# Recurrent mixer: block inverses turned by 128x128 transposes, products between a head layout and a chunk layout

### Which function is being tuned?

```python
def wkv_scan(r, w, k, v, kk, a, s0, reverse):
    xs = tuple(jnp.swapaxes(t, 0, 1) for t in (r, w, k, v, kk, a))

    def step(s, inp):
        r_t, w_t, k_t, v_t, kk_t, a_t = inp
        sa = jnp.einsum("bhvk,bhk->bhv", s, kk_t)
        s = (s * w_t[:, :, None, :] - sa[..., None] * (kk_t * a_t)[:, :, None, :]
             + v_t[..., None] * k_t[:, :, None, :])
        return s, jnp.einsum("bhvk,bhk->bhv", s, r_t)

    s_fin, o = lax.scan(step, s0, xs, reverse=reverse)
    return jnp.swapaxes(o, 0, 1), s_fin
```

### What does the change do?

From the second level on, the two kinds of product no longer keep the layout. The turn of a tile is two 128x128 transposes, one for each direction, instead of eight 64x64 matmuls; since such a transpose also exchanges what is on the partition halves and what is in the column blocks, the turned inverse has heads on the partition halves and chunks in the columns. The x product then reads chunks on the partition halves and writes heads there, into two PSUM banks a tile; the w product goes back. The masking and the adding on VectorE read two banks in one instruction. The score matrix gets the unit diagonal, and so does the last mask, so that the last step is a copy instead of an add. The first level is as before.

```diff
@@ -1939,6 +1939,29 @@
                             mm = nc.tensor.matmul(bank[HALVES[cp], q * C:(q + 1) * C], src[HALVES[cp], q, :], R.ident[HALVES[cp], HALVES[cp]], start=True, stop=True)
                     return mm
 
+                def pairs_turned(bank, src):
+                    for d in range(2):
+                        mm = nc.tensor.transpose(bank[:, d * P:(d + 1) * P], src[:, 2 * d:2 * d + 2, :].rearrange("p q n -> p (q n)"), R.ident[:, :])
+                    return mm
+
+                def to_heads(t, left, right):
+
+                    for d in range(2):
+                        for h in range(2):
+                            for cp in range(2):
+                                mm = nc.tensor.matmul(B[2 * t + cp][HALVES[h], d * C:(d + 1) * C], left[HALVES[cp], 2 * d + h, :],
+                                                      right[HALVES[cp], 2 * d + h, :], start=True, stop=True)
+                    return mm
+
+                def to_chunks(t, left, right):
+
+                    for d in range(2):
+                        for cp in range(2):
+                            for h in range(2):
+                                mm = nc.tensor.matmul(B[2 * t + h][HALVES[cp], P + d * C:P + (d + 1) * C], left[HALVES[h], 2 * d + cp, :],
+                                                      right[HALVES[h], 2 * d + cp, :], start=True, stop=True)
+                    return mm
+
                 def blocks_times(bank, left, right):
                     for q in range(4):
                         for cp in range(2):
@@ -1950,7 +1973,8 @@
                     for l in range(NL):
                         for t in tiles:
                             pe.wait_ge(act_done, act_at(f"tr{l - 1}_{t}.{j}" if l else f"t0_{t}.{j}"))
-                            blocks_times(B[t], AT[:, t], T[:, t]).then_inc(pe_done, pe_inc(f"x{l}_{t}.{j}"))
+                            mm = to_heads(t, AT[:, t], T[:, t]) if l else blocks_times(B[t], AT[:, t], T[:, t])
+                            mm.then_inc(pe_done, pe_inc(f"x{l}_{t}.{j}"))
                         if more and l == 0:
                             pe.wait_ge(up_in, 48 * j + 96)
                             pe.wait_ge(dve_done, dve_at(f"bonus.{j}"))
@@ -1967,7 +1991,8 @@
                             if l == 0:
                                 pe.wait_ge(act_done, act_at(f"tm{(1, 0, 2)[t]}{'bba'[t]}.{j}"))
                             left, right = (TI, XM) if l < NL - 1 else (XM, TI)
-                            blocks_times(B[3 + t], left[:, t], right[:, t]).then_inc(pe_done, pe_inc(f"w{l}_{t}.{j}"))
+                            mm = to_chunks(t, left[:, t], right[:, t]) if l else blocks_times(B[3 + t], left[:, t], right[:, t])
+                            mm.then_inc(pe_done, pe_inc(f"w{l}_{t}.{j}"))
                         if more and l == 0:
                             pe.wait_ge(act_done, act_at(f"th0.{j + 1}"))
                             lora("rate0", j + 1)
@@ -1976,7 +2001,7 @@
                         if l < NL - 1:
                             for t in tiles:
                                 pe.wait_ge(dve_done, dve_at(f"up{l}_{t}.{j}"))
-                                blocks_turned(B[t], T[:, t]).then_inc(pe_done, pe_inc(f"tr{l}_{t}.{j}"))
+                                pairs_turned(B[2 * t], T[:, t]).then_inc(pe_done, pe_inc(f"tr{l}_{t}.{j}"))
 
                 def products(j):
                     for t in tiles:
@@ -2196,7 +2221,7 @@
                     for l in range(NL - 1):
                         for t in tiles:
                             act.wait_ge(pe_done, pe_at(f"tr{l}_{t}.{j}"))
-                            nc.scalar.activation(TI[:, t, :, :], four(B[t][:, 0:256]), ACT.Copy).then_inc(act_done, act_inc(f"tr{l}_{t}.{j}"))
+                            nc.scalar.activation(TI[:, t, :, :], four(B[2 * t][:, 0:256]), ACT.Copy).then_inc(act_done, act_inc(f"tr{l}_{t}.{j}"))
                         if more and l == 0:
                             rate(j + 1)
                         if l == 1 and j:
@@ -2371,15 +2396,17 @@
                     i.then_inc(dve_done, dve_inc(f"p{t}.{j}"))
 
                 by_d = lambda ap: ap.rearrange("p (d h) n -> p d h n", d=2)
+                by_side = lambda ap: ap.rearrange("p (d s) n -> p s d n", d=2)
+                both_banks = lambda t, at: R.PS[:, 2 * t:2 * t + 2, at:at + P].rearrange("p s (d n) -> p s d n", d=2)
                 level_mask = lambda i: merge[:, :, i, :].unsqueeze(2).broadcast_to([P, 2, 2, C])
 
                 def first_inverse(t, j):
                     masked(t, j)
                     dve.wait_ge(dve_done, dve_at(f"p{t}.{j}"))
-                    v.tensor_tensor(by_d(XM[:, t, :, :]), by_d(AT[:, t, :, :]), level_mask(0), ALU.mult).then_inc(dve_done, dve_inc(f"m{t}.{j}"))
+                    v.tensor_tensor(AT[:, t, :, :], AT[:, t, :, :], eye[:, :].unsqueeze(1).broadcast_to([P, 4, C]), ALU.add)\
+                        .then_inc(dve_done, dve_inc(f"m{t}.{j}"))
                     dve.wait_ge(dve_done, dve_at(f"m{t}.{j}"))
-                    v.tensor_tensor(TI[:, t, :, :], XM[:, t, :, :], eye[:, :].unsqueeze(1).broadcast_to([P, 4, C]), ALU.add)\
-                        .then_inc(dve_done, dve_inc(f"ti{t}.{j}"))
+                    v.tensor_tensor(by_d(TI[:, t, :, :]), by_d(AT[:, t, :, :]), level_mask(0), ALU.mult).then_inc(dve_done, dve_inc(f"ti{t}.{j}"))
 
                 def rest_masked(j):
                     first_inverse(1, j)
@@ -2442,13 +2469,22 @@
                     for l in range(NL):
                         for t in tiles:
                             dve.wait_ge(pe_done, pe_at(f"x{l}_{t}.{j}"))
-                            v.tensor_tensor(by_d(XM[:, t, :, :]), by_d(four(B[t][:, 0:256])), level_mask(1 + l), ALU.mult).then_inc(dve_done, dve_inc(f"xm{l}_{t}.{j}"))
+                            if l == 0:
+                                i = v.tensor_tensor(by_d(XM[:, t, :, :]), by_d(four(B[t][:, 0:256])), level_mask(1), ALU.mult)
+                            else:
+                                i = v.tensor_tensor(by_side(XM[:, t, :, :]), both_banks(t, 0), merge[:, :, 1 + l, :].unsqueeze(1).broadcast_to([P, 2, 2, C]), ALU.mult)
+                            i.then_inc(dve_done, dve_inc(f"xm{l}_{t}.{j}"))
                         if more:
                             in_level(l, "xm", j + 1)
                         for t in tiles:
                             dve.wait_ge(pe_done, pe_at(f"w{l}_{t}.{j}"))
-                            dst = T if l < NL - 1 else TI
-                            v.tensor_tensor(dst[:, t, :, :], dst[:, t, :, :], four(B[3 + t][:, 0:256]), ALU.add).then_inc(dve_done, dve_inc(f"up{l}_{t}.{j}"))
+                            if l == 0:
+                                i = v.tensor_tensor(T[:, t, :, :], T[:, t, :, :], four(B[3 + t][:, 0:256]), ALU.add)
+                            elif l < NL - 1:
+                                i = v.tensor_tensor(by_side(T[:, t, :, :]), by_side(T[:, t, :, :]), both_banks(t, P), ALU.add)
+                            else:
+                                i = v.tensor_copy(by_side(TI[:, t, :, :]), both_banks(t, P))
+                            i.then_inc(dve_done, dve_inc(f"up{l}_{t}.{j}"))
                         if more:
                             in_level(l, "up", j + 1)
                     chains(j)
@@ -3315,11 +3351,13 @@
         early = (a0 < b0) if d == 0 else (a0 > b0)
         pairs[:, :, 0, d] = early[:, None]
         pairs[:, :, 1, d] = (early | (a0 == b0))[:, None]
-        merge[:, d, 0] = early & (a0 // 2 == b0 // 2)
+        same_token = a0 == b0
+        merge[:, d, 0] = same_token | (early & (a0 // 2 == b0 // 2))
         for i, m in enumerate(LEVELS):
 
             late = (a0 > b0) if d == 0 else (a0 < b0)
             merge[:, d, 1 + i] = late & (a0 // (2 * m) == b0 // (2 * m)) & (a0 // m != b0 // m)
+        merge[:, d, len(LEVELS)] += same_token
     put("score_masks", pairs)
     put("merge_masks", merge)
     put("halves", same)
```

### Where does the old version spend its time?

How to read it: one execution, slowest core, us unless ns; L and a number is a source line. 1 busy time by engine, 2 the same in 40 slices (tenths; PEclk the granted TensorE clock), 3 DMA queues, 4 the chain that set the end, 5 groups by cost and what they waited for, 6 DMA issues and landing times. The chain is left out here.

```text
span 1688.1 us, 33755 instructions
## 1 busy us (share of the span) xinstructions
PE 1509.6 (89%) x13439; PEld 1234.6 (73%) x13439; DVE 1168.0 (69%) x1567; ACT 746.3 (44%) x1148; POOL 266.1 (16%) x278
## 2 busy tenths in 40 slices
PE   4789999799999997989999998978898999999981
PEld 1456666699999996576776777857777888888871
DVE  1159883689877736576777777564588788889874
ACT  3112223542323234352452442243477777778863
POOL 3321110332222220110101101001101111011111
PEclk8799998899999989999999997886999999999996
DMA  8795651188766502201101010041998999999984
GB/s 325 218 325 187 201 190 50 66 262 248 245 205 215 167 31 77 82 7 43 33 23 43 8 43 4 4 171 56 360 361 315 348 365 367 392 390 368 364 307 156
DMA packets 157424, 321.55 MB, mean 190 GB/s; under 512 B 13155, under 2 KB 104629, under 8 KB 151157
## 3 DMA queue, kind: packets, MB, share of 16 engines
q1 hardware_dynamic: 129590, 200.79, 33.1%
q0 software_dynamic: 26416, 114.28, 19.6%
q10 hardware_dynamic: 1296, 4.72, 0.7%
HBM read 298.63 MB, written 24.25 MB: 191 GB/s over the span
## 5 line engine op out<-in xcount | busy, mean ns | idle before, releaser
L3177 DVE TENSOR_TENSOR gate_up_low<-expert_gate_up,gate_up_high 128x1408 fp32r<-128x1408 f32 x107 | 168.7, 1621 | 27.2 <-ACT gate_up_high L3101 26.9
L3001 PE MATMUL banks<-gate_up_high,gathered_split 128*128 128x512 f32 (+1 forms) x432 | 167.7, 388 | 11.7 <-DVE gate_up_low L3177 6.7
L3003 PE MATMUL banks<-gate_up_high,gathered_split 128*128 128x512 f32 (+1 forms) x432 | 164.2, 380 | 0.0
L3002 PE MATMUL banks<-gate_up_low,gathered_split 128*128 128x512 f32 (+1 forms) x432 | 163.5, 379 | 0.0
L3101 ACT ACTIVATE gate_up_high<-expert_gate_up 128x1408 fp32r<-128x1408 f32 x107 | 144.0, 1375 | 33.7 <-PE banks L3003 25.8
L3173 DVE TENSOR_TENSOR down_low<-front,down_high 128x1024 fp32r<-128x1024 f32 x99 | 118.8, 1220 | 52.4 <-ACT down_high L3094 52.1
L3094 ACT ACTIVATE down_high<-front 128x1024 fp32r<-128x1024 f32 x99 | 102.7, 1053 | 76.8 <-PE banks L3003 61.4
L1358 DVE SCALAR_TENSOR_TENSOR mod_sums<-next_mod_w,silu_cond,mod_sums 128x2048 f32<-128x2048 f32 x48 | 125.5, 2661 | 2.0 <-DMA mod_sums<-in_mod_b 2.0
L1207 PE MATMUL banks<-ffn_in_high,gate_up_w_high 128*128 128x384 f32 x352 | 119.2, 338 | 4.6 <-DVE ffn_in_low L1339 4.6
L1209 PE MATMUL banks<-ffn_in_high,gate_up_w_low 128*128 128x384 f32 x352 | 118.8, 337 | 0.0
L1208 PE MATMUL banks<-ffn_in_low,gate_up_w_high 128*128 128x384 f32 x352 | 118.7, 337 | 0.0
(11 more groups left out here) (455 smaller groups left out, 3489.3 us busy)
## 6 DMA issues: line engine op xcount, KB each, us to landing
front<-in_moe_w_down POOLq DMA_DIRECT2D x99, 512.0 KB, 5.7
expert_gate_up<-in_moe_w_up SPq DMA_DIRECT2D x57, 704.0 KB, 8.5
expert_gate_up<-in_moe_w_gate SPq DMA_DIRECT2D x57, 704.0 KB, 8.9
next_mod_w<-in_mod_w POOLq DMA_DIRECT2D x24, 1024.0 KB, 5.2
late_w<-in_mod_w POOLq DMA_DIRECT2D x16, 1024.0 KB, 5.2
mixed_by_channel<-in_moe_w_up SPq DMA_DIRECT2D x19, 704.0 KB, 9.4
mixed_by_channel<-in_moe_w_gate SPq DMA_DIRECT2D x19, 704.0 KB, 8.4
front<-in_ffn_w_gate SPq DMA_DIRECT2D x22, 512.0 KB, 6.1
```

The costliest lines, as they stand in the source:

```text
L3001: nc.tensor.matmul(out, a[0], b[0], start=first, stop=False)
L3002: nc.tensor.matmul(out, a[0], b[1], start=False, stop=False)
L3003: return nc.tensor.matmul(out, a[1], b[0], start=False, stop=last)
L3177: v.tensor_tensor(WL[:, u % SPLIT, :], raw[u % RAW], WH[:, u % SPLIT, :], ALU.subtract).then_inc(low, 1)
```

### What were the times without the change?

| | |
|---|---|
| median of 3 runs | 1692.44 us (1691.04 to 1696.71) |
| span of the profiled execution, from first to last instruction | 1688.1 us |
| time of an execution (the runs above, start and end included) | 1691.04 to 1696.71 us |
| mean granted TensorE clock | 0.932 |
| PE / DVE / ACT busy over the span | 89% / 69% / 44% |
| levels of all six pairs | first product starts at 727.3 us, last at about 1075.9 us |

### Did it help?

Faster: a run takes 1.6% less time than it did.

The changed kernel takes 1666.51 us (median of 4 runs, 1664.07 to 1668.60), beside 1693.13 us of the kernel before: a ratio of 0.984 (95% interval 0.983 to 0.986), 26.6 us less. The prediction was 1679 us, with a range down to 1671 us.

What follows compares the result with a forecast made beforehand. Neither TensorE nor VectorE was taken as full; how fast a tile goes round the ring of levels was the bound. Gains of 10 us (x waits), 2 us (w waits) and 2 us (last pair) made 14 us: 1679 us, range 1671 to 1688.

Steps and rivals of the forecast that it cites:

- The turn: Turn between two levels: two 128x128 transposes take 0.38 us against 0.72, so about 0.3 us goes from the chain.
- The products: Products of the levels: three tiles take 1.0 us instead of 1.6, the first one about 0.2 us less.
- The failed step: In the levels' ring of short steps: only the first tile's time counts, others follow behind; 0.5 us per level start.
- the sum: Whole kernel: 10 us at x product waits, 2 us at w waits, 2 us in the last pair; gain 14 us.
- that term: VectorE's waits in the levels: 24 x 0.4 = 10 us for x products, 10 x 0.2 = 2 us for w.
- One term of the sum: VectorE's 10 waits for w products, 9.2 us in all: 10 x 0.2 = 2 us gained.
- The last pair: Last pair's levels: no next pair's work fills VectorE's waits, TensorE's work is the limit; another 2 us gained.
- The rival: TensorE, emptier in the scan, gets a lower clock: 30 us more, ending at about 1709 us; chance of slower 0.04.
- VectorE's new instructions: Masks and adds on VectorE: as many elements as before.

### Why the time came out below the predicted range

**The cause.** Predicted were 1679 us (1671 to 1688); the kernel took 1666.51 us, where the kernel before took 1693.13. The change shortens TensorE's work on a tile, and the levels are a ring in which VectorE and ScalarE followed at TensorE's pace, 0.47 us a tile, and now follow at 0.34. Eight 64x64 matmuls of a product used two quadrants of the array before (a quadrant is the half of the rows read by and the half of the columns written by) and use four now; measured alone, 48 such matmuls take 3.02 us in two quadrants and 1.63 us in four, whether they share a PSUM bank or not. Two 128x128 transposes take the place of eight matmuls. The levels of a pair of heads fell from 21.83 to 18.39 us, those of the last pair from 16.80 to 12.84 us, together 21.2 us of the 26.6 us. With matmuls issued twice so that products took 0.35 us a tile, and turns about as long as before, and nothing else touched, the levels went back to 20.83 us and the kernel to 1687.95 us, 21.4 us of the gain, of which some 6 us are stops in which TensorE waits for instructions. About 8 us of the gain hang on the turn's being two instructions a tile and not eight, though the levels of the first five pairs are no shorter for that (below).

By the Trainium skill, page TensorEngine Tiling (Array Packing), section Tiling Modes, a 64x64 tiling has four independent tiles; the patterns measured alone agree (5.81, 3.02 and 1.63 us for one, two and four). Two transposes and eight products by turns, measured alone, took 0.76 us a round (187.74 to 188.50), where the transposes by themselves take about 0.22 us and the products about 0.24. The Trainium skill, page TensorEngine Tiling (Array Packing), section Key Properties, says that a change of tiling mode drains the engine; the 0.3 us that are over agree with a drain at each of the two changes, though no run shows that it is one. The kernel makes such changes twice a level as well, and gains all the same.

**The turn** was forecast to give 0.3 us a level start, from the 0.38 us of two transposes elsewhere in the kernel. Until ScalarE's copy it gave 0.24 us (0.72 to 0.48), but until the next product 0.41 us (1.44 to 1.03): in the kernel before, ScalarE's copy of the first tile ended 0.33 us before the product began (877.43, 877.76), and TensorE was at the turns of the other two tiles meanwhile; now those turns are over sooner, and the copy ends 0.17 us before the product begins (804.89, 805.06).

**The products** were forecast by a pattern in the same kernel that goes through different row and column halves: three tiles in 1.0 us instead of 1.6, the first one 0.2 us less. Measured: 1.00 instead of 1.57, and the first 0.15 less (0.68 to 0.53). So far the sizes held: 0.56 us off VectorE's idle time where 0.5 was forecast. That different row and column halves are the reason was part of the forecast; putting the matmuls in another order (1668.3 us) or back in one PSUM bank (1665.7 us) gave nothing back, and the patterns measured alone show it (3.02 us in two quadrants, 1.63 us in four).

**The failed step** is the one before the sum: "Only the first tile's time counts, since the others follow behind it." The forecast counted VectorE's idle time ahead of its masks and adds, and that term held: this idle time fell from 32.0 us (22.8 before masks, 9.2 before adds) to 18.3 (10.3 and 8.0), by 13.7 us, where the whole sum gave 14. The other 12.6 us of the 26.3 us by which the mixer got shorter are not idle time of that kind, and they are as much as the forecast was short. The tiles behind the first one followed at TensorE's 0.47 us a tile, and now follow at 0.34 ((1.09 - 0.41) / 2), so that the three masks of a level shrank from 1.36 to 1.09 us. That is 0.27 us a level which has nothing to do with the idle time ahead of them, and it is there even where that idle time was short: the step to level 5 had only 0.27 us of idle, and became 0.62 us shorter. The adds that TensorE had held back shrank alike (1.35 to 1.08). For the first five pairs the forecast had 8 us before masks (20 times 0.4) and 2 us before adds; from the first masks to the last they gave 5 x 3.44 = 17.2 us, 5.4 of them by such shorter groups, and the stretch right behind, with the last level's masks (1.36 to 1.02) and the copies for its adds (1.35 to 1.09), which the sum left out, another 3.1 us. The last pair's levels hold another 2.0 us of this kind, and 2.0 us lie behind them.

One term of the sum was too large: of the ten waits before adds, five are in the first level, which the change leaves as it was (1.03 us each before and after). The other five gave 0.26 us each, 1.3 us and not 2.

**The last pair** was forecast at 4 x 0.4 + 2 = 3.6 us, and its levels gave 3.96: right in size, and TensorE was indeed their limit (busy for 18.20 of 18.20 us before). Behind them came 2.0 us more, 1.6 of it in a stretch with the same instructions, 15.85 us long at a mean granted clock of 0.68 before and 14.28 us at 0.88 now. That is luck of the profiled execution and not the change: with the products of the levels in another order the stretch took 15.75 and 15.80 us, at 0.67 and 0.68.

**What was not in the sum at all:** the number of TensorE's instructions. With the turn done by 64x64 matmuls in four quadrants, the levels of the first five pairs were as short as with transposes (18.42 us), yet the kernel took 1674.35 us, 7.8 us more, 6.1 us of it in the last two pairs. There TensorE had 13439 records again instead of 12431, and idled up to 1 us with its inputs ready. These stops are waits for instructions: they fall at one place in every 256 records of TensorE, end 1.2 to 1.6 us after a packet of instructions (16384 bytes) has landed, and they come to 6.4 us with the 64x64 turn, to 0.4 us in the changed kernel. In the kernel before, the same number of records went by at the slower pace, 256 in 3.7 us in the last pair's levels, and there are no such stops at all. By the Trainium skill, page Runtime: NRT & Kernel Launch, section Instruction fetch mechanics, each engine's instructions come in by blocks of 256, 16 KiB, and the fetch stays hidden because the dispatch is slower. The size of the blocks agrees with the trace; that the fetch stays hidden does not, once matmuls go by at about 30 ns each.

**The rival** was a lower granted clock in the emptier scan. It did not come: the levels ran at 1.00 in both kernels, and the mixer as a whole at 0.96 before and 0.97 after. The Trainium skill, page TensorE: Matmul & The Clock Gate, section Part 4: PE-mode transpose, says that transposes do not count as busy time for the clock as matmuls do; with six of them in every level here the clock stayed at 1.00, so the effect is not seen here.

VectorE's new instructions were taken to cost what the old ones did. Three masks over two banks end in 1.09 us, and adds turned into copies left the time at 1665.74 us: right.

### What carries over to other kernels?

When small matmuls are packed in the array, count the quadrants that a tile's work uses, not the order or the banks: a layout that sends blocks crosswise half of the time nearly doubles the rate (48 matmuls in 1.63 us instead of 3.02). In a ring of engines that hand tiles on, count the time of the first tile and also the difference in pace times the tiles behind it, wherever a slower engine was feeding a faster one. And count the instructions: replacing eight matmuls by two transposes was worth 7.8 us here, though the levels of the first five pairs were as short with either, as TensorE otherwise ran out of instructions. A rise of the number of records in a stretch that gets faster is worth a look at the instruction packets in the list of transfers.

### What did the runs show of the hardware?

- A quadrant takes 116 ns for a 64x64 fp32 matmul with 64 moving columns; one, two and four quadrants in use give 5.81, 3.02 and 1.63 us for 48. Same row half or same column half makes no difference (3.02 and 3.01 us).
- Straight and crossed blocks may come four at a time (1.68 us) but not 24 at a time (2.84 us).
- Changing between 128x128 transposes and 64x64 matmuls cost about 0.3 us a round of two changes (0.76 us against some 0.46).
- TensorE's instructions come in packets of 16384 bytes, about one for every 256 of its records (62 packets between 690 and 1110 us in the kernel before, 55 in the changed one). Where 13439 and more records were issued at the four-quadrant pace, it stopped for up to 1.8 us at one place in each 256, until 1.2 to 1.6 us after a packet had landed: 4.7 to 8.9 us in all in five runs, 0.4 us with 12431 records, none in the kernel before, with 13439 at the two-quadrant pace (288 records in 4.20 us).
- The granted clock in the same stretch behind the last pair's levels was 0.67, 0.68 and 0.88 in kernels with nearly the same levels, and the stretch took 15.75, 15.80 and 14.28 us.
